# Small fp32 products of a decoder step placed on parts of the matmul array

**Profiler page.** The page is one execution under the profiler, slowest core; times in us unless marked ns, Lnnn a source line. Parts: engine busy times, 40 slices in busy tenths (PEclk is TensorE's granted clock), DMA queues, the critical chain, the costliest instruction groups (busy, mean ns, idle before and its releaser), DMA issues.

```text
span 668.1 us, 9642 instructions
## 1 busy us (share of the span) xinstructions
PE 638.2 (96%) x3813; PEld 543.2 (81%) x3813; DVE 514.8 (77%) x599; ACT 351.1 (53%) x353; POOL 150.5 (23%) x81
## 2 busy tenths in 40 slices
PE   8999999988999999999789999999999999999894
PEld 5999899988998896588668888888888888888651
DVE  4325446699767586877669999999999999999787
ACT  4538423322226252003307787777777777777733
POOL 0000504422312521300031211112212222200657
PEclk9999999999999999999779999999999999999997
DMA  8982112111611224098257999999999999998453
GB/s 282 379 303 64 64 64 64 64 64 64 189 64 64 86 82 137 13 340 340 72 216 297 393 378 410 421 404 409 412 410 416 395 419 406 419 408 323 134 168 134
DMA packets 48994, 163.16 MB, mean 244 GB/s; under 512 B 4342, under 2 KB 23626, under 8 KB 36668
## 3 DMA queue, kind: packets, MB, share of 16 engines
q1 hardware_dynamic: 42092, 137.22, 54.0%
q0 software_dynamic: 6864, 25.43, 10.2%
HBM read 142.67 MB, written 19.96 MB: 243 GB/s over the span
## 4 chain that ended last, share of the span: by engine, by line
PE 88%; DVE 7%; ACT 2%; POOL 1%; issue 1%; DMA 1%; SPq 0%; DVEq 0%
PE bank L1925 27%; PE bank L1937 13%; PE bank L1650 7%; PE bank L1651 7%; PE bank L1807 5%; PE bank L1643 5%; PE bank L1687 4%; PE bank L1915 2%; PE bank L1842 1%; PE bank L1887 1%; PE bank L2029 1%; PE bank L1947 1%; PE bank L1817 1%; PE bank L2041 1%; PE bank L1614 1%; PE bank L1615 1%
## 5 line engine op out<-in xcount | busy, mean ns | idle before, releaser
L1438 DVE TENSOR_TENSOR RA<-FA,RA 128x2048 fp32r<-128x2048 f32 x93 | 212.8, 2289 | 20.7 <-ACT RA L928 20.1
L928 ACT ACTIVATE RA<-FA 128x2048 fp32r<-128x2048 f32 x93 | 179.0, 1925 | 43.1 <-PE bank L1925 27.1
L1925 PE MATMUL bank<-RA 128*128 128x512 f32 x768 | 186.1, 398 | 2.0 <-DVE RA L1443 2.0
L1925 PEld LDWEIGHTS bank<-RA 128*128 128x128 f32 x768 | 142.2, 190 | 33.0 <-issue 2.3
L1650 PE MATMUL bank<-RA 128*128 128x272 f32 x432 | 109.1, 290 | 0.0
L1651 PE MATMUL bank<-RA 128*128 128x272 f32 x432 | 108.5, 288 | 0.0
L1937 PE MATMUL bank<-RA 128*128 128x512 f32 x384 | 89.9, 390 | 1.4 <-DVE RA L1448 1.4
L1937 PEld LDWEIGHTS bank<-RA 128*128 128x128 f32 x384 | 72.0, 188 | 16.5 <-DVE RA L1448 1.6
L1650 PEld LDWEIGHTS bank<-RA 128*128 128x128 f32 x432 | 81.5, 189 | 0.2 <-issue 0.2
L1651 PEld LDWEIGHTS bank<-RA 128*128 128x128 f32 x432 | 81.4, 188 | 0.0
L1072 DVE TENSOR_TENSOR RA<-FA,RA 128x2048 fp32r<-128x2048 f32 (+1 forms) x18 | 48.6, 2698 | 26.9 <-ACT RA L775 26.6
(11 more groups left out here) (271 smaller groups left out, 795.6 us busy)
## 6 DMA issues: line engine op xcount, KB each, us to landing
FA<-w_up SPq DMA_DIRECT2D x32, 1024.0 KB, 7.4
FA<-w_gate SPq DMA_DIRECT2D x32, 1024.0 KB, 7.1
FA<-w_down SPq DMA_DIRECT2D x32, 1024.0 KB, 7.8
FA<-w_in SPq DMA_DIRECT2D x13, 1024.0 KB, 5.1
y_by_slot<-FA POOLq DMA_DIRECT2D x14, 512.0 KB, 7.4
y_by_slot<-FA POOLq DMA_DIRECT2D x1, 5120.0 KB, 21.0
FA<-w_out SPq DMA_DIRECT2D x4, 1024.0 KB, 5.0
FA<-x_prompt SPq DMA_DIRECT2D x8, 256.0 KB, 5.4
```

The costliest lines, as they stand in the source:

```text
L928: nc.scalar.activation(split[split_slot(bi, j)][0], raw[place], ACT.Copy).then_inc(m_hi, 1)
L1438: tt_(sl[1], raw[place], f(sl[0]), ALU.subtract).then_inc(m_lo, 1)
L1925: last = mm(out[:, :], xgT[par][x_][:, kt, :], w[w_][:, t, :], start=(kt == 0 and i == 0), stop=(kt == KT - 1 and i == 2))
```

**Timings so far.**

| what | value |
|---|---|
| median of 3 runs | 670.03 us (669.58 to 670.36) |
| span of the profiled execution | 668.1 us |
| PE (matmul) busy | 638.2 us, 96% |
| VectorE (DVE) busy | 514.8 us, 77% |
| ScalarE (ACT) busy | 351.1 us, 53% |
| GpSimd (POOL) busy | 150.5 us, 23% |
| level products, L1687 | 30.7 us, 256 records |
| sample state updates, L1817 | 7.9 us, 16 records |
| router logits, L1842 | 9.9 us, 80 records in two forms |
| chain that ended last | PE 88%, DVE 7%, ACT 2% |

**Reference program.**

```python
proj = x @ w_in                                   # q, f, i, g, gb, gc, cx
qh = silu(q);  logf = logaddexp(log(lb), log1p(-lb) + log_sigmoid(fz));  kh = -expm1(logf)
# recurrence per head (4 heads, 128 x 128 state), computed by chunks:
decay = exp(where(causal, b[t] - b[s], -inf))     # b = cumsum(logf)
att = einsum('bhtk,bhtsk,bhsk->bhts', qc, decay, kc)
o = einsum('bhtk,bhkv->bhtv', qc * exp(b), S) + einsum('bhts,bhsv->bhtv', att, vc)
S_new = exp(b_last) * S + einsum('bhsk,bhsv->bhkv', kc * exp(b_last - b), vc)
o = group_rms(o) * silu(g)
yc = group_rms(gb * shortconv(gc * cx))           # 3 taps
x = layer_norm(ALPHA * x + concat(o, yc) @ w_out)
logits = x @ w_router + router_bias               # 16 experts
# best group of 4 experts, then its top 2; gates normalised
x = layer_norm(ALPHA * x + sum_e gates[e] * (silu(x @ w_gate[e]) * (x @ w_up[e])) @ w_down[e])
```

**Change tried.** Levels 1 to 6 are computed as two products of 64 keys x 64 queries, one on each half of the array's columns, and level 7 as one such block, which VectorE takes with a plain copy. The samples' keys and values are laid out by head on four groups of 32 partitions; the 8 state products then run in groups of three, each on the rows of its head and into its own bank, after tiles 0, 2 and 4. GpSimd masks all values at once. The router logits are computed by expert: the router's 16 columns (padded to 32) are the stationary operand, the 8 row blocks go to four groups of 32 columns, the result is copied out and a product with a 0/1 matrix sums the four groups and turns the tile to tokens. Copies for the last tiles move from ScalarE to VectorE. Some semaphores are merged.

```diff
+        def level_blocks(li):
+            return [(0, 0, 64)] if li == LEVELS else [(0, 0, 0), (64, 64, 64)]
+        def update_bank(n):
+            return bank[(1, 2, 6)[n % 3]]
+        def logit_bank(tt):
+            return bank[7 if tt % 2 == 0 else 4]
...
-            for h in range(1, H):
-                pool.wait_ge(s_sus, 2 * h)
-                mask_values(h)
+            nc.gpsimd.tensor_tensor(v_msk, v_tok_s.unsqueeze(1).broadcast_to([P, DB, P]), seq_mask, ALU.mult).then_inc(s_vm, 1)
...
+            for h in range(H):
+                last = nc.scalar.activation(v_tok_s[h * NS:(h + 1) * NS, :], v_tok[0:NS, 4, h * P:(h + 1) * P], ACT.Copy)
+            last.then_inc(s_vs, 1)
...
+                    elif li == LEVELS:
+                        nc.vector.tensor_copy(att[0:64, h, :, 64:P], src[0:64, :, 64:P]).then_inc(s_pc, 1)
...
-                nc.vector.tensor_copy(k_tok_s[0:NS], bank[4][0:NS, :].rearrange("p (h k) -> p h k", h=H)).then_inc(s_ktc, 1)
+                nc.vector.tensor_copy(k_tok_s, bank[4][:, 0:P]).then_inc(s_ktc, 1)
...
-                if tt < H:
-                    new_states(tt)
+                if tt in (0, 2):
+                    new_states(tt // 2)
             lo(NCH + 3)
+            new_states(2)
...
-                        last = mm(bank[4 + p % 3][:, cols], lf[:, h, cols], rf[:, h, cols], start=True, stop=True)
+                        if li == 0:
+                            last = mm(bank[4 + p % 3][:, cols], lf[:, h, cols], rf[:, h, cols], start=True, stop=True)
+                            continue
+                        for rows, keys, queries in level_blocks(li):
+                            left = slice(c * P + keys, c * P + keys + 64)
+                            right = slice(c * P + queries, c * P + queries + 64)
+                            last = mm(bank[4 + p % 3][rows:rows + 64, right], lf[:, h, left], rf[:, h, right],
+                                      start=True, stop=True)
...
-                                last = tr(bank[4][0:NS, h * P:(h + 1) * P], k[:, h, SEQ:T], ident)
+                                last = mm(bank[4][h * NS:(h + 1) * NS, 0:P], k[:, h, SEQ:T], ident, start=True, stop=True)
...
-                pe.wait_ge(s_vm, h + 1)
-                for g in range(2):
-                    if h:
-                        pe.wait_ge(s_s0n, 2 * h + g - 1)
-                    mm(bank[1 + g][:, :], k_tok_s[0:NS, h, :], v_msk[0:NS, 4 * g:4 * g + 4, :],
+                pe.wait_ge(s_vm, 1)
+                for n in range(3 * run, min(3 * run + 3, 2 * H)):
+                    g, h = n // H, n % H
+                    if n == 2:
+                        pe.wait_ge(s_ol, NTT)
+                    if n >= 3:
+                        pe.wait_ge(s_s0n, n - 2)
+                    mm(update_bank(n)[:, :], k_tok_s[head_rows[h], :], v_msk[head_rows[h], 4 * g:4 * g + 4, :],
                        start=True, stop=True).then_inc(s_sus, 1)
...
                 for kt in range(KT):
-                    last = mm(bank[6][0:rows, tt * E:(tt + 1) * E], x1T[tt // 2][:, kt, c0:c0 + rows], wr[:, kt, :],
-                              start=(kt == 0), stop=(kt == KT - 1))
-                return last
+                    j = kt % 4
+                    last = mm(logit_bank(tt)[32 * j:32 * j + 32, 0:rows], wr[:, kt, :],
+                              x1T[tt // 2][:, kt, c0:c0 + rows], start=(kt < 4), stop=(kt >= 4))
+                last.then_inc(s_le, 1)
+
+            def logits_to_tokens(tt):
...
+                mm(bank[6][0:rows, tt * E:(tt + 1) * E], logit_t[tt % 2][:, 0:rows], sum_groups,
+                   start=True, stop=True).then_inc(s_lt, 1)
...
+            turn_x1(2)
+            logits(1)
+            logits_to_tokens(0)
+            turn_x1(3)
+            logits(2)
+            logits_to_tokens(1)
+            logits(3)
+            turn_x1(4)
+            logits_to_tokens(2)
+            logits_to_tokens(3)
+            logits(4)
+            logits_to_tokens(4)
```

More of the change, by code:

```diff
@@ L95, in constants @@
     p = np.arange(P)
-    c = np.zeros((P, C_N), np.float32)
+    c = np.zeros((P, C_N + E), np.float32)
+    c[:, C_N:C_N + E] = p[:, None] % 32 == np.arange(E)[None, :]
     c[:, C_ID:C_ID + P] = np.eye(P)
@@ L112, in constants @@
     s[:, SM_VAL:SM_VAL + NTT] = (np.arange(NTT)[None, :] * P + p[:, None]) < T
-    s[:, SM_SEQ:SM_SEQ + DB] = (p[:, None] // DS) == np.arange(DB)[None, :]
+    s[:, SM_SEQ:SM_SEQ + DB] = (p[:, None] % NS // DS) == np.arange(DB)[None, :]
     c[:, C_QM:C_QM + DB * NS] = (np.arange(NS)[None, :] // DS == np.arange(DB)[:, None]).reshape(1, -1)
@@ L188, in build @@
         state = fa(E0, NC * H * P).rearrange("p (c h v) -> p c h v", c=NC, h=H)
-        k_tok_s = fa(Q0 + H * T, 512).rearrange("p (h k) -> p h k", h=H)
+        k_tok_s, v_tok_s = fa(Q0 + H * T, P), fa(Q0 + H * T + P, P)
         v_msk = fa(Q0 + H * T + 512, DB * P).rearrange("p (b v) -> p b v", b=DB)
@@ L212, in build @@
         xg = [fa(56 * K, D), fa(60 * K, D)]
-        wr = fa(Z0, KT * E).rearrange("p (k e) -> p k e", k=KT)
+        wr = fa(Z0 + 1544, 2 * KT * E).rearrange("p (k e) -> p k e", k=KT)
+        logit_t = [fa(Z0 + 1544 + 2 * KT * E + P * i, P) for i in range(2)]
+        sum_groups = fa(Z0 + 1544 + 2 * KT * E + 2 * P, E)
+        assert 1544 + 2 * KT * E + 2 * P + E <= H * T
         silu_g, hbuf = fa(64 * K, 512), fa(66 * K, 512)
@@ L232, in build @@
         s_id, s_w0, s_h0, s_l0 = sem("ident_in"), sem("w0_first_half_in"), sem("hi_first_half"), sem("lo_first_half")
-        s_const, s_mask, s_par, s_s0 = sem("const_in"), sem("mask_in"), sem("param_in"), sem("s0_in")
+        s_const, s_par, s_s0 = sem("constants_and_masks_in"), sem("param_in"), sem("s0_in")
         s_x = [sem(f"x_in{i}") for i in range(2 * NTT)]
@@ L238, in build @@
         s_xt, s_xh, s_xl = sem("x_transposed"), sem("xT_hi"), sem("xT_lo")
-        s_pt, s_pp = sem("param_transposed"), sem("param_ready")
+        s_small_t, s_small_c = sem("small_table_turned"), sem("small_table_copied")
         s_zero, s_fill = sem("zero_tile"), sem("slots_filled")
@@ L244, in build @@
         s_qx, s_kx = sem("q_decayed"), sem("k_decayed")
-        s_cb, s_cbt, s_cbo, s_cbs = sem("conv_tail"), sem("conv_tail_t"), sem("conv_tail_out"), sem("conv_state_stored")
+        s_cb = sem("conv_tail")
         s_kt, s_ktc = sem("k_transposed"), sem("k_token_major")
@@ L259, in build @@
         s_xr, s_lnp, s_lnp2, s_wr = sem("residual_in"), sem("ln1_params_in"), sem("ln2_params_in"), sem("router_in")
-        s_xr0 = sem("residual_zeroed")
+        s_xr0 = sem("padding_zeroed")
         s_w, s_wc = sem("mix_out"), sem("mix_added")
         s_var, s_std, s_xgn, s_x1 = sem("ln_var"), sem("ln_std"), sem("ln_scaled"), sem("ln_out")
-        s_1t, s_1c, s_lg = sem("x1_transposed"), sem("x1T_copied"), sem("logits_token_major")
+        s_1t, s_1c, s_1d, s_lt = sem("x1_transposed"), sem("x1T_copied"), sem("x1T_last_copied"), sem("logits_token_major")
+        s_le, s_lc, s_ld = sem("logits_by_expert"), sem("logits_copied_by_act"), sem("logits_copied_by_dve")
         s_rl, s_re = sem("logit_shifted"), sem("logit_exp")
@@ L491, in _ @@
                     sp.dma_start(s0, a["state_hgrn"][0].rearrange("b h k v -> k b h v")).then_inc(s_s0, 16)
-            sp.wait_ge(s_cbo, 1)
-            sp.dma_start(a["out_conv_prompt"][0, 0, :, :], cb_out[0:2, :]).then_inc(s_cbs, 16)
-            sp.dma_start(a["out_conv_sample"][0].rearrange("b j n -> (b j) n"), cb_out[2:18, :]).then_inc(s_cbs, 16)
+            sp.wait_ge(s_small_c, 3)
+            sp.dma_start(a["out_conv_prompt"][0, 0, :, :], cb_out[0:2, :]).then_inc(s_out, 16)
+            sp.dma_start(a["out_conv_sample"][0].rearrange("b j n -> (b j) n"), cb_out[2:18, :]).then_inc(s_out, 16)
             sp.wait_ge(s_kt, H + 1)
@@ L508, in _ @@
             sp.wait_ge(s_cl, 5)
-            sp.dma_start(wr, a["w_router"].rearrange("(k p) e -> p k e", p=P)).then_inc(s_wr, 16)
+            sp.dma_start(wr[:, :, 0:E], a["w_router"].rearrange("(k p) e -> p k e", p=P)).then_inc(s_wr, 16)
+            sp.dma_start(sum_groups, a["const_f32"][:, C_N:C_N + E]).then_inc(s_wr, 16)
             sp.dma_start(rt[:, 448:464], a["router_bias"].unsqueeze(0).broadcast_to([P, E])).then_inc(s_wr, 16)
@@ L600, in _ @@
                     sp.dma_start(a["out_sample"].rearrange("b t n -> (b t) n"), xr[0:NS, tt, :]).then_inc(s_out, 16)
-            sp.wait_ge(s_out, 16 * NTT)
-            sp.wait_ge(s_cbs, 32)
+            sp.wait_ge(s_out, 16 * (NTT + 2))
             sp.wait_ge(s_sto, 16)
@@ L652, in _ @@
             nc.gpsimd.tensor_tensor(sg[:, 4, 0:P], sg[:, 4, 0:P], h_gain_s, ALU.mult).then_inc(s_sg, 1)
[L654 to L661, removed]
+            seq_mask = small[:, SM_SEQ:SM_SEQ + DB].unsqueeze(2).broadcast_to([P, DB, P])
+            pool.wait_ge(s_vs, 1)
+            nc.gpsimd.tensor_tensor(v_msk, v_tok_s.unsqueeze(1).broadcast_to([P, DB, P]), seq_mask, ALU.mult).then_inc(s_vm, 1)
```

(128 more changed lines are left out.)

9 lines of the change are left out of this document (4 added, 5 removed).

**Estimate beforehand.** TensorE was taken to bound the changed stretches, with routing and experts following. Levels 5.5 + state updates 5.0 + logits 3.9 = 14.4 us off 670.0 gave 655.6 us, range 650.5 to 661.5.

**After the run.** The edit saved 2.4% of the run time.

The changed kernel takes 653.57 us (median of 6 runs, 652.68 to 656.98); the kernel before took 669.58 us (median of 6, 669.24 to 670.36). The ratio is 0.9762, 95% interval 0.9742 to 0.9781: 16.0 us less. The spread of the changed kernel is wider here (4.3 us against 1.1).

The account below looks back on a forecast made before the run.

Parts of the forecast that it names:

- TensorE bounds the stretch, and savings reach the end: In the changed stretches the chain of waits runs through TensorE almost without gap, so savings reach the end nearly whole.
- State updates, 5.0 us forecast: Samples' state updates: four groups plus mask wait, 8.3 us, become three runs on separate row groups, 3.3 us; 5 us saved.
- Logits, 3.9 us forecast: Router logits: first tile 1.86 to about 0.5 us, and after the last normalisation 5.0 to about 2.5; 3.9 us saved.
- Level products, 9.8 us if the halves overlap, 5.5 us taken: Levels 1 to 7 as 64-column halves: about 9.8 us saved if they overlap; 5.5 us counted with half of the overlap.
- The hedge towards "no overlap": Level products: if weight loads go one behind the other, records keep about 54 ns, only the last level gains; 5.5 counted.
- The other side, 672 us, through drains, serial halves and late VectorE work: Mode switches drain the array, halves run serially with twice the records, VectorE holds the last mixes: about 672 us; slower 0.03.

**Why the prediction was right.**

The forecast was 655.6 us, 14.4 us less; measured were 653.57 us against 669.58, 16.0 us less. The cause of the gain is three shorter pieces of TensorE work on the path that sets the end. With the level products put back alone the kernel reached 0.9864 of the time before instead of 0.9762, so they are worth 6.8 us; with the state updates put back 0.9844, 5.5 us; with the logits put back 0.9821, 4.0 us. The sum of the three is 16.3 us. These figures go by the changed kernel's 0.9762; measured a second time it was 0.979 with a wide interval (0.9736 to 0.9843), and each would be 1.9 us less by that, with intervals that overlap. The traces don't hang on it: they give 7.5 us for the levels at full clock, 5.4 for the updates and 3.7 for the logits.

**TensorE bounds the stretch, and savings reach the end.** Right. Between the start of the routing and the end of the execution the lead changed from 13.25 to 13.5 us in the profiled executions. The expert phase behind is as long as before. Over all eight profiled executions of the kernels with and without parts of the change, this last stretch varied between 344.2 and 345.9 us, so 0.25 us is well within what it varies by itself.

**State updates, 5.0 us forecast.** Right: from the first update to the second half's mixes the trace shows 13.8 us instead of 19.2, 5.4 less, and the time of the kernel says 5.5. Eight products of 32 x 128 by 32 x 512 took 1.91 to 1.98 us a pair when both stood on the same 32 rows, and 1.06 us for three on three different row groups (as for the last two). With the updates put back alone, that stretch was 19.2 us again. VectorE's state work hid behind the mixes as assumed, though the forecast called it 17 us: its 32 operations were busy for 8.6 us in all.

**Logits, 3.9 us forecast.** Right: from the second half's mixes to the start of the routing it takes 35.9 us instead of 39.6, 3.7 us less, and with the logits put back alone the kernel's time shows 4.0 us. The first tile fell from 1.69 to 0.57 us on the chain, and from the end of the last normalisation to the routing it takes 2.2 us (306.73 to 308.92) where it took 5.0 (317.14 to 322.17).

**Level products, 9.8 us if the halves overlap, 5.5 us taken.** The forecast of 9.8 us took four levels at 1.7 us, levels 4 and 5 at 0.6 each (only their fourth head counts, which waits for VectorE) and the last level at 1.8; 5.5 us hedged this against no overlap. The halves overlap. With neighbouring records on different column halves a level of 64 records took 2.15 us, 34 ns each; with four products of one half in a row it took 2.70 us, 42 ns; the last level, all on one half, took 63 ns a record. The hedge towards "no overlap" was the step that fell short: it took 5.5 us where the kernel's time shows 6.8. But the full 9.8 us did not come either, because its terms were mis-sized and one was missing:

- A level was put at 1.9 us after and 3.57 before; it took 2.15 to 2.22 after, and levels 1 and 2 took 3.77 before. The last saved 1.55 instead of 1.8, and levels 4 and 5 saved 0.47 instead of 0.6 in their last head. (The record without overlap was put at 54 ns, half of 111; half is 55.5, and on one half it measured 63.)
- The first full-width product behind a level takes 0.32 us on the chain instead of 0.13, 0.2 us more behind each of levels 1, 2, 4, 5 and 6; behind a full-width level it was 0.13 (99.00 us in the chain of the kernel before). Behind level 3 narrow products follow in both kernels. This is the missing term. The Trainium skill, TensorEngine Tiling (Array Packing), section Key Properties, says that changing the tiling mode drains TensorE. By that rule each return to full width costs a stop, and the trace agrees, with those 0.2 us. It does not show the drain itself: the weights of that product take 0.19 us to load and began only 0.07 us ahead of it (97.05 us) instead of 0.27 (98.73 us in the kernel before), so a load that is no longer hidden fits as well, whatever holds it back. The sum at full clock is then 2 x 1.62 + 1.41 + 2 x 0.47 + 1.35 + 1.55 - 5 x 0.2 = 7.5 us, and 7.5 us is what the execution with dummy products shows, which kept its clock (level 7 ends at 190.62 instead of 198.13 us).
- The clock was not thought of, and it costs time in both forms. In four profiled executions with the halves TensorE idled 3.08 us ahead of the fourth head of levels 4 and 5, and in or behind every one of these eight idle times its granted clock fell to 0.50: from the start of level 1 to the end of level 7 they took 98.2 to 99.5 us. With dummy products that left 0.51 us of idle the clock stayed at 1.00 and the stretch took 95.4 us. The full level products took 102.9 us in the kernel before, at full clock, and 106.0 us in the kernel where they alone were put back, whose clock fell twice. So half clock takes 2.9 to 4.1 us. Like against like, the halves are worth 7.5 us at full clock and 6.6 to 7.8 us with the falls. The clock therefore explains why level 7 ended only 3.7 us earlier in the first pair of traces, as only the changed kernel's lost its clock there; it does not explain why 9.8 us did not come.

So the forecast of the levels was close because it took a chance-weighted middle, and that is in part luck: the overlap was doubted though it came, and what it is worth was put 2.3 us too high (9.8 against 7.5).

The Trainium skill, TensorEngine Tiling (Array Packing), section Theoretical Speedup, allows up to twice for a small dimension of at most 64. Here the same kind of record (64 columns wide, 64 columns moving) took 63 ns with all on one half and 34 ns with the halves in turn, 1.9 times, so the trace agrees.

**The other side, 672 us, through drains, serial halves and late VectorE work.** What the return to full width costs is small (about 0.2 us each), the halves are not serial, and VectorE did not hold the last mixes, which ran without a gap (16.89 us for 72 records, 16.70 before).

**What to carry to other kernels.**

Small fp32 products of TensorE should be placed on different column or row groups, and neighbours in the queue should stand on different groups: in this kernel 34 ns a record with the half changing each time, 42 with it changing every 8, 63 with all on one half. Price such a change by the records in the trace that already run in that manner, add about 0.2 us for each return to full width, and look where another engine ends the next wait, for there a faster TensorE only idles longer. Where it then idles, read the granted clock behind it; here work that nobody needs, put into a gap of 3.08 us, kept the clock up in the one execution that was profiled and shortened the stretch by 2.9 to 4.1 us, though the kernel's median did not show it clearly. And compare traces at the same clock: with the clock lost on one side only, the levels seemed worth 3.7 us, half of what they are.

**What was not expected of the hardware.**

- The clock fell in or behind all eight idle times of 3.08 us and both of 1.96 us (full level products, in the kernel with the rest of the change), and stayed at 1.00 behind both of 1.95 us (the kernel before), both of 2.58 us (the halves one behind the other) and both of 0.51 us. The length of the gap alone doesn't tell it.
- A slower order of the level products, 2.70 against 2.15 us a level, took the same time in all within the noise (0.9784 and 0.979 of the time before). In the profiled executions this order cost 2.7 us, and half clock cost the alternating one 2.9 us, so that the stretch took 98.1 and 98.2 us; why the clock stayed up behind 2.58 us of idle is open.
- Records on one column half cost 63 ns each in a row of 32, but 42 ns where the half changes every 8. A change of half after 8 records thus already brings most of the gain, and why was not found out.
